# Order of the expert batches in a two-layer mixture-of-experts kernel: the wide experts move from the first batches to the last

## The diff under test

The ranks are counted from the fewest rows up, and the wide positions become the last four instead of those right behind the named ones. Batches 1 to 5 then hold two narrow experts each, batches 6, 7 and 8 the four wide ones (before: 1, 2 and 3 wide, 4 to 8 narrow). The token lists are made in four groups, each for four experts; they now begin at expert position 0 instead of 2, so the first list covers batches 0 and 1 (before: 1, 2 and 3). The bases of rows and the two slots of the first `moe_w1` and second `moe_w3` slab change with it. The number of slabs, batches, matmuls, stores and gathers is the same.

```diff
-MOE_SLOTS = [1, 2, 5, 4, 0, 6, 3, 7]
+MOE_SLOTS = [4, 2, 5, 1, 0, 6, 3, 7]
...
-STRIPS = [UNITS if NAMED <= p < NAMED + WIDE else UNITS - 1 for p in range(EXPERTS)]
+STRIPS = [UNITS if p >= EXPERTS - WIDE else UNITS - 1 for p in range(EXPERTS)]
...
-LISTS = [(NAMED + QUAD * g) % EXPERTS for g in range(EXPERTS // QUAD)]
+LISTS = [QUAD * g for g in range(EXPERTS // QUAD)]
...
 def column(c_):
-    return (c_ - 1) % BATCHES
+    return c_
...
-                    link(tt(matrix, heads(key, RANKED), over(key, RANKED), ALU.is_gt))
+                    link(tt(matrix, heads(key, RANKED), over(key, RANKED), ALU.is_lt))
...
-                    link(ts(narrow, rank, float(WIDE), float(STRIP), ALU.is_ge, ALU.mult))
+                    link(ts(narrow, rank, float(RANKED - WIDE), float(STRIP), ALU.is_lt, ALU.mult))
...
-                link(ts(narrow, rank, float(WIDE), op0=ALU.min))
+                link(ts(narrow, rank, -float(RANKED - WIDE), 0.0, ALU.add, ALU.max))
...
-                    if column(c_) in LIST_START:
-                        pool.wait_ge(es["list_taken"], l * len(LISTS) + LIST_START.index(column(c_)) + 1)
+                    if c_ == 1 or c_ in LIST_START:
+                        pool.wait_ge(es["list_taken"], l * len(LISTS) + max(LIST_START.index(s) for s in LIST_START if s <= c_) + 1)
```

## The program it belongs to

```python
D_MODEL, N_EXPERTS, TOP_K, EXPERT_FF, DEPTH = 1024, 16, 2, 512, 2

def hier_moe(h, lw):
    t = h.reshape(-1, D)
    ...  # top-1 group of 4, top-2 experts in it; gate: (tokens, 16), two entries not zero
    a = jnp.einsum("nd,edf->nef", t, lw["moe_w1"])
    b = jnp.einsum("nd,edf->nef", t, lw["moe_w3"])
    y = jnp.einsum("nef,efd->nd", jax.nn.silu(a) * b * gate[..., None], lw["moe_w2"])
    return y.reshape(B, T, D)

for l in range(DEPTH):
    xp, k_l, v_l, s_l = context_layer(xp, c_ctx, lw)      # ends in x + g2 * hier_moe(...)
    xs = latent_layer(xs, c, cache_k[:, l], cache_v[:, l], state_ssm[:, l], lw)
```

## The kernel as it stood

| what | value |
|---|---|
| median of 3 runs | 1246.88 us (1239.22 to 1247.97) |
| profiled execution, its own time | 1246.88 us |
| its span in the profile | 1245.0 us |
| TensorE (PE) busy | 1110.2 us, 89% |
| VectorE (DVE) busy | 561.3 us, 45% |
| ScalarE (ACT) busy | 290.4 us, 23% |
| mean granted TensorE clock | 0.955 |
| moved by DMA | 333.27 MB, mean 268 GB/s |

### One profiled run, no edit

The page is one execution under the profiler, slowest core; times in us unless marked ns, Lnnn a source line. Parts: engine busy times, 40 slices in busy tenths (PEclk is TensorE's granted clock), DMA queues, the critical chain, the costliest instruction groups (busy, mean ns, idle before and its releaser), DMA issues.

```text
span 1245.0 us, 18459 instructions
## 1 busy us (share of the span) xinstructions
PE 1110.2 (89%) x7505; PEld 546.5 (44%) x7505; DVE 561.3 (45%) x1436; ACT 290.4 (23%) x717; POOL 94.7 (8%) x112
## 2 busy tenths in 40 slices
PE   4899998698998999888789999968999899997776
PEld 1465544375456333222235655435755733332222
DVE  1266886466347311211162678945744732111124
ACT  0247412223122110000021772132331311100000
POOL 0020002210001000000021000040000100000001
PEclk9899999899999999988989999978999899998988
DMA  8570134877936999999973103374495499999995
GB/s 356 194 192 1 68 93 125 263 279 272 397 146 237 427 412 416 426 428 427 419 269 112 66 27 102 117 175 186 169 386 206 162 420 426 400 428 427 428 426 195
DMA packets 76967, 333.27 MB, mean 268 GB/s; under 512 B 28095, under 2 KB 30535, under 8 KB 58439
## 3 DMA queue, kind: packets, MB, share of 16 engines
q1 hardware_dynamic: 69479, 308.04, 63.0%
q0 software_dynamic: 7392, 23.93, 5.8%
HBM read 314.38 MB, written 17.56 MB: 267 GB/s over the span
## 4 chain that ended last, share of the span: by engine, by line
PE 73%; DMA 15%; DVE 5%; issue 3%; ACT 3%; SPq 1%; another core or an unknown queue 0%; DVEq 0%; ACTq 0%
PE bank L565 69%; DMA ring<-in_moe_w_dram 10%; PE bank L568 4%; DMA ring<-in_w_in_dram 2%; ACT arena L1465 2%; DMA ring<-in_ada_w_dram 1%; DVE x L1786 1%; DMA ring<-in_w_out_dram 1%; DVE arena L1778 1%; DVE ring L1786 1%; DVE x L1778 1%; DVE small L1786 0%; DVE small L2100 0%; DVE hT L1778 0%
## 5 line engine op out<-in xcount | busy, mean ns | idle before, releaser
L565 PE MATMUL bank<-ring,arena 128*32 128x512 f32 (+1 forms) x2240 | 381.1, 601 | 26.4 <-issue 12.1
L565 PE MATMUL bank<-arena 128*32 128x512 f32 (+3 forms) x1632 | 305.5, 564 | 27.3 <-issue 15.5
L1465 ACT ACTIVATE arena<-bank 128x512 f32<-128x512 f32 (+3 forms) x302 | 128.8, 473 | 596.3 <-PE bank L568 411.2
L565 PE MATMUL bank<-ring,hT 128*128 128x512 f32 x576 | 257.8, 603 | 5.7 <-DMA ring<-in_w_in_dram 2.8
L565 PEld LDWEIGHTS bank<-ring,arena 128*32 128x32 f32 (+1 forms) x2240 | 113.1, 116 | 216.3 <-issue 216.1
L565 PEld LDWEIGHTS bank<-ring,hT 128*128 128x128 f32 x576 | 109.4, 194 | 134.2 <-issue 128.9
L565 PEld LDWEIGHTS bank<-arena 128*32 128x32 f32 (+2 forms) x1632 | 90.0, 123 | 107.1 <-issue 92.4
L1778 DVE TENSOR_TENSOR arena<-bank,mrow 128x512 f32<-128x512 f32 x36 | 24.9, 692 | 233.6 <-PE bank L565 220.9
L565 PE MATMUL bank<-hT,ring 128*128 128x384 f32 x384 | 128.2, 488 | 0.0
L565 PEld LDWEIGHTS bank<-hT,ring 128*128 128x128 f32 x384 | 71.2, 190 | 46.8 <-issue 1.3
L568 PE MATMUL bank<-const,arena 128*128 128x128 f32 x443 | 66.6, 286 | 20.8 <-DVE arena L1778 10.1
(11 more groups left out here) (157 smaller groups left out, 852.4 us busy)
## 6 DMA issues: line engine op xcount, KB each, us to landing
ring<-in_moe_w_dram SPq DMA_DIRECT2D x60, 2048.0 KB, 19.5
arena<-in_moe_w_dram SPq DMA_DIRECT2D x36, 2048.0 KB, 22.6
ring<-in_ada_w_dram SPq DMA_DIRECT2D x24, 2048.0 KB, 8.9
ring<-in_w_in_dram SPq DMA_DIRECT2D x14, 2048.0 KB, 9.7
ring<-in_w_out_dram SPq DMA_DIRECT2D x4, 2048.0 KB, 10.4
expert_dram<-arena SPq DMA_DIRECT2D x16, 512.0 KB, 19.6
tok_dram<-arena POOLq DMA_DIRECT2D x6, 512.0 KB, 2.9
arena<-in_na_rpb_dram SPq DMA_DIRECT2D x16, 96.0 KB, 7.0
```

Of the source, the lines that this page charges most:

```text
L565: return nc.tensor.matmul(out, lhsT, rhs, start=start, stop=stop)
L1465: return nc.scalar.activation(out, in_, func, **kw)
```

## On the chip

Slower: a run takes 1.4% more time than it did.

| | before | after |
|---|---|---|
| median | 1244.51 us (4 runs, 1239.22 to 1247.97) | 1261.82 us (4 runs, 1260.47 to 1267.07) |
| ratio to before | | 1.0143 (95%: 1.0113 to 1.0172) |
| span of the profiled execution | 1245.0 us | 1265.3 us |
| TensorE busy | 1110.2 us | 1114.5 us |
| mean granted TensorE clock | 0.955 | 0.947 |

The account below looks back on a forecast made before the run. The prediction took the weight stream to bound the experts, with more TensorE work left behind it after the change: 1246.9 + 14 (7 us in each of two layers) - 1.5 = about 1259 us, range 1247 to 1270.

Parts of the forecast that it names:

- The stream bounds the experts, and moves the same bytes: Expert stages: the weight stream at about 427 GB/s sets the pace, 4.9 us a slab; no byte moved away or added.
- The last slab lands at about the same time: End of the second layer's weight stream: the stream stays full and its last slab lands near 1217 us, as before.
- the strongest way to the other side: Early wide batches held slots and cost stream time; with last batches at full clock, more is won than lost: 1240 us.
- The TensorE work left behind the stream grows by 7 us a layer: End of each expert stage: 47 us of TensorE against 27 us of stream from batch 6; 7 us later, 14 over two layers.
- 1 to 2 us come back from the end of the layer and the smaller first list: Last store but one and the gather behind it find a free queue, first list is smaller: perhaps 1 to 2 us in all.
- Sum: Whole kernel: 1246.9 + 14 - 1.5 = about 1259 us; slower by over 1% was given 0.48.

## Looking back

### Why the prediction was right, and which term was mis-sized

The kernel became slower by 1.43% (1.13 to 1.72%), 17.3 us at the medians (1244.51 to 1261.82), and the main cause is the TensorE work left when the weight stream of each layer ends: 26.8 us of it in the second layer after, 12.5 us before. With the wide experts moved from the last three batches to batches 4, 5 and 6 of the changed kernel, and its token lists and their late gather left as they were, the leftover was 15.7 us and the ratio to the kernel before fell to 0.9983 (0.9955 to 1.0011). The granted clock does not explain the loss: its mean was 0.948 in the profile of that kernel, 0.947 in that of the changed one and 0.955 before.

- **The stream bounds the experts, and moves the same bytes.** This held. Both kernels moved 333.27 MB, and in the stretches of 20 us in which TensorE was starved the stream ran at 418 to 431 GB/s in both. With one slab a layer left out ahead of batch 6 the changed kernel became faster by some 8.7 us (ratio 1.0073, 1.0042 to 1.0103), near the 9.8 us that two slabs at 4.9 us are. The Trainium skill ("Perfetto Trace Analysis", Roofline) puts the practical ceiling of a single active core at its 16 DMA engines, about 435 GB/s in all; the trace agrees, at 427 GB/s.
- **The last slab lands at about the same time.** This was nearly so. Counted from the start of batch 0 the stream took 227.3 us before and 223.7 after. About 2 us of that is a slower stretch in the kernel before (382 GB/s over 20 us, at the wide batches at the front); the strongest way to the other side, slots held so long by early wide batches that the stream loses time, was thus real, but only of this size. What the rest is was not tried.
- **The TensorE work left behind the stream grows by 7 us a layer.** This is the term that was mis-sized. It was forecast to go from 13 to 20 us; in the second layer it went from 12.5 to 26.8, so by 14.3, and in the first it was 25.0 us after. The prediction counted six phases from the last slabs of batch 6 on (its w2), taking TensorE to be idle up to them. The last wait for weights came two phases earlier, at batch 6's w3: from 1183.47 us on TensorE ran eight phases without a wait for weights, 66.5 us, while the stream needed only 39.7 us more. A phase that needs one new slab gives the stream 4.9 us of work and TensorE over 7; from the first such phase on, TensorE falls behind, and the work ahead of it in line counts too. In numbers: when the y phase of batch 6 began, at 1200.94 us, 22.3 us of stream were left and not 27, and TensorE took 49.0 us from there and not 47. That leftover is no longer tied to the stream: with a further slab taken from it behind batch 6 the weights ended 5.6 us earlier and the ratio stayed at 1.0152 (1.0114 to 1.0190), while the same slab left out of the kernel before gave 0.9941 (0.9917 to 0.9965).
- **1 to 2 us come back from the end of the layer and the smaller first list.** This held for the gather, and in the first layer alone. Before, at the end of the first layer, VectorE waited 5.3 us for a transfer, by its place the gather of rows, whose last part was issued at 628.93 us; it went on at 631.51, some 2.8 us behind the last y phase. After, the last gather was issued at 636.86 and the y phase ended at 643.41, and nothing waited for it. So the first layer's stage grew by 12.4 us up to the end of its last y phase (236.1 to 248.5 us) and by 9.6 us up to the first addition behind it. At the end of the second layer nothing came back (15.2 and 15.3 us). The first list gave nothing that can be seen: batch 0 of the first layer began 2.3 us later. The kernel after was also 2.3 us quicker between the expert stages; what made it so was not looked into.
- **Sum.** Twice 7 us less 1.5, so 12.5 us, was forecast and 17.3 us measured, inside the range of 1247 to 1270 us. In the profiled pair the terms of the second layer are +14.3 for the leftover and -3.6 for the stream, 10.6 us net (rounded) where 7 was forecast, and the first layer gave 9.6. That the sum came near was in part luck: two misses of opposite sign, on the leftover and on the stream, made it better than its terms.

The late gather of batch 2 was not foreseen, and is visible: TensorE waited 4.0 and 4.8 us for it. It cost nothing that can be measured. With the gather set free of the second list the ratio was 1.0129 (1.0094 to 1.0163), and the expert stage took 249.7 instead of 250.4 us: the last weights that TensorE waited for landed 183.1 us after the start of the stage instead of 183.9, so what TensorE gained early it had nearly all lost again by then.

With two and with four narrow batches behind the wide ones the stream too was 2 to 3 us shorter than before (224.6 and 225.2 us), but the leftover 2 to 3 us longer (15.7 and 14.9 us), and the stage came out at 240.2 and 240.1 us against 239.8. Part of that leftover is the last y phase itself, which took 8.80 us there and 7.11 before, at a granted clock of 0.69 in the stretch from 1220 to 1225 us in the first of them. Why the clock fell there and not before was not tried.

### What to carry to other kernels

When a stream of loads bounds a loop whose iterations need different amounts per unit of compute, put the load-heavy iterations last and the compute-heavy ones early: the time is the stream plus the compute left when it ends, and the stream hardly depends on the order as long as its buffers come free (223.7 to 227.3 us in the four orders run here). To size that leftover, go back from the end to the last wait for a load and count all compute from there; it may lie well ahead of the last load. A wait ahead of that point that is not one for the stream need not be worth anything by itself: here one of 4.0 and 4.8 us gave nothing measurable when it was taken away.

### What the hardware showed that was not expected

- TensorE ran slowly after a wait for weights. Before, it was idle for 4.7 us ahead of the last b phase, whose first 20 records then took 5.20 us (from 1209.06); the granted clock from 1210 to 1215 us was 0.60, a mean of the two levels of 1.2 and 2.4 GHz. After, the same 20 records came 1.55 us behind a busy phase and took 2.77 us. On these records a stream-bound end thus paid 2.4 us that work behind the stream did not; over the whole b phase it was 1.5 us (10.9 and 9.35), as the gap behind the 20 records was 0.33 us before and 1.22 after. The Trainium skill ("TensorE: Matmul & The Clock Gate", What's actually happening) says that a clock gate sets TensorE's rate by how busy it has been recently; the trace agrees. The chain before (start us, us, what):

```profile
1206.94 2.12 issue
1209.06 5.20 PE bank L565 x20
1214.25 0.33 issue
```

- VectorE needed 5.3 us to pass its branch on the largest expert count at the end of the first layer after, though it waited for nothing that the profile shows. Its chain (start us, us, what):

```profile
628.10 0.07 DVEq L2500
628.18 5.30 issue
633.48 0.05 DVEq L2515
```

  It cost little, since TensorE was in its b phase meanwhile: that phase ended at 633.12 us and VectorE's product behind it began at 633.67, so TensorE waited 1.64 us for it where it waited 1.20 in the kernel before. The chain of the kernel before has no such piece there; what fills the 5.3 us was not looked into.
